# A decoder layer on eight cores: an earlier second bank, taps, sums and down-projection weights moved

## The edit

Six things are moved. The first two late adaLN blocks may use two PSUM banks instead of one. Each of the last 14 GLU units (with two exceptions in their order) is followed by three taps instead of two; so fewer follow k (8 instead of 13 in the third chunk) and q (one behind each of ten chunks). In a step of the attention loop VectorE does the sums after the pieces instead of before them. Rows of a gate come one block later in the list. Weights `("dl", 5)` of the last down projection no longer go through the ring, but into `dwR`, which lies over u2 tiles 4 and 5, which are finished; `gain2`, which lay there, goes to a ring slot. With that the first of the nine tiles is computed like the others, half by half, and not with the last two row blocks of both halves at the end.

```diff
--- before.py
+++ after.py
@@ -58,11 +58,11 @@
         out = []
         for b in range(8):
             out.append(("ada", v, b))
-            if b > 1 and b % 2 == 0:
+            if b > 2 and b % 2 == 1:
                 out.append(("row", v, b // 2 - 1))
-        return out + [("row", v, 3)]
-
-    late = rows(2) + [("ada", v, b) for b in range(8) for v in (3, 4)] + rows(5)
+        return out
+
+    late = rows(2) + [("ada", v, 0) for v in (3, 4)] + [("row", 2, 3)] + [("ada", v, b) for b in range(1, 8) for v in (3, 4)] + rows(5) + [("row", 5, 3)]
     conv = [("conv", i8, c, h) for i8 in CORD for c in range(3) for h in range(2)]
     steps = [late[0:2], conv[0:2]]
     late, conv = late[2:], conv[2:]
@@ -114,7 +114,7 @@
     out += [("wo", k) for k in (3, 6, 7)]
     for th in range(3):
         out += [("gu", j) for j in range(*FT[th])]
-        out += [("dn", th, n, h) for n in range(4) for h in range(2)] if th < 2 else [("dl", k) for k in (1, 2, 5)]
+        out += [("dn", th, n, h) for n in range(4) for h in range(2)] if th < 2 else [("dl", k) for k in (1, 2)]
     return out
 
 
@@ -244,7 +244,7 @@
         pe_done, act_done, dve_done = flag("pe_done"), flag("act_done"), flag("dve_done")
         ring_in = [landed(f"ring{i}_in") for i in range(NRING)]
         wo_in = {k: landed(f"wo{k}_in") for k in (0, 1, 2, 4, 5)}
-        dx_in, du_in, dv_in = landed("dx_in"), landed("du_in"), landed("dv_in")
+        dx_in, du_in, dv_in, dw_in = landed("dx_in"), landed("du_in"), landed("dv_in"), landed("dw_in")
         c_in, b_in, g0_in = landed("c_in"), landed("b_in"), landed("g0_in")
         const_in, ident_in, mask_in, rope_in = landed("const_in"), landed("ident_in"), landed("mask_in"), landed("rope_in")
         state_in, cache_in = landed("state_in"), landed("cache_in")
@@ -362,7 +362,8 @@
         dxR = place("dxR", [128, 4096], BF16, UT + 27648)
         duR = place("duR", [128, 4096], BF16, YO)
         dvR = place("dvR", [128, 4096], BF16, YO + 8192)
-        gain2 = place("gain2", [128, D], F32, YO + 16384)
+        dwR = place("dwR", [128, 4096], BF16, YO + 16384)
+        gain2 = place("gain2", [128, D], F32, RING + 8192 * (SLOT[("gu", 42)] % NRING))
         bias2 = place("bias2", [128, D], F32, YO + 24576)
         junk = place("junk", [128, D], BF16, YO + 32768)
         tmp2 = place("tmp2", [128, D], F32, RING + 8192 * (SLOT[("gu", 43)] % NRING))
@@ -407,13 +408,6 @@
                     pool.wait_ge(pe_done, ("gate", 15))
                     for k in (4, 5):
                         wo_in[k].up(e.dma_start(out=woR[k][:], in_=wo[k]), "all")
-                if key == ("dl", 5):
-                    pool.wait_ge(pe_done, ("gu", 42, 0, 1))
-                    pool.wait_ge(pe_done, ("gu", 43, 0, 1))
-                    du_in.up(e.dma_start(out=duR[:], in_=w5[19]), "all")
-                    pool.wait_ge(pe_done, ("gu", 42, 1, 1))
-                    pool.wait_ge(pe_done, ("gu", 43, 1, 1))
-                    dv_in.up(e.dma_start(out=dvR[:], in_=w5[20]), "all")
                 load(*key)
                 if key == ("ada", 0, 6):
                     g0_in.up(e.dma_start(out=g0R[:], in_=w1[0]), "all")
@@ -435,6 +429,13 @@
                 if key == ("gu", 36):
                     pool.wait_ge(pe_done, ("down", 1))
                     dx_in.up(e.dma_start(out=dxR[:], in_=w5[16]), "all")
+            pool.wait_ge(pe_done, ("gu", 42, 0, 1))
+            pool.wait_ge(pe_done, ("gu", 43, 0, 1))
+            du_in.up(e.dma_start(out=duR[:], in_=w5[19]), "all")
+            pool.wait_ge(pe_done, ("gu", 42, 1, 1))
+            pool.wait_ge(pe_done, ("gu", 43, 1, 1))
+            dv_in.up(e.dma_start(out=dvR[:], in_=w5[20]), "all")
+            dw_in.up(e.dma_start(out=dwR[:], in_=w5[21]), "all")
 
         def sp_program(e):
             sp = Lane(e, None, final)
@@ -505,7 +506,7 @@
             copy_out.up(e.dma_start(out=vwin_s, in_=cachev[:, 8:128, :]))
             copy_out.up(e.dma_start(out=conv_s, in_=stconv[:, 8:30, :]), "all")
             sp.wait_ge(pe_done, ("gu", 43))
-            sp.wait_ge(ring_in[SLOT[("dl", 5)] % NRING], SLOT[("dl", 5)])
+            sp.wait_ge(dw_in, "all")
             lng2_in.up(e.dma_start(out=gain2[:], in_=lngb[2:3, :].broadcast_to([128, D])), "gain")
             sp.wait_ge(lng2_in, "gain")
             lng2_in.up(e.dma_start(out=bias2[:], in_=lngb[3:4, :].broadcast_to([128, D])), "all")
@@ -745,7 +746,7 @@
                 pe_done.up(ins, (*u, h))
 
             for v, b in [a[1:] for a in PRE_A]:
-                ada_cols(v, b, (4,))
+                ada_cols(v, b, (4, 5))
             pe.wait_ge(rope_in, "all")
             pe.wait_ge(mask_in, "all")
             pe.wait_ge(cache_in, "all")
@@ -870,6 +871,9 @@
                                 elif k == 4:
                                     pe.wait_ge(dv_in, "all")
                                     r = dvR
+                                elif k == 5:
+                                    pe.wait_ge(dw_in, "all")
+                                    r = dwR
                                 else:
                                     r = slot("dl", k)
                                 c0 = (kc % 2) * 2048 + n * 512
@@ -880,14 +884,8 @@
                     for t in range(9):
                         pe.wait_ge(dve_done, ("hT", 42, t // 3))
                         pe.wait_ge(dve_done, ("hT", 43, t // 3))
-                        if t == 0:
-                            for n2 in range(2):
-                                last(("dn", 2, n2, t), take2(("dn", 2, n2, t)), range(0, 10), n2, t)
-                            for n2 in range(2):
-                                last(("dn", 2, n2, t), bank[("dn", 2, n2, t)], range(10, 12), n2, t)
-                        else:
-                            for n2 in range(2):
-                                last(("dn", 2, n2, t), take2(("dn", 2, n2, t)), range(0, 12), n2, t)
+                        for n2 in range(2):
+                            last(("dn", 2, n2, t), take2(("dn", 2, n2, t)), range(0, 12), n2, t)
 
         def act_program(e):
             act = Lane(e, act_done, final)
@@ -1187,8 +1185,8 @@
                     if tuple(a) == (1, 0):
                         stat(7)
                     if tuple(a) == (2, 2) or a[0] > 3 or tuple(a) == (3, 2):
-                        tap(2)
-                        taps = taps[2:]
+                        tap(3)
+                        taps = taps[3:]
 
             dve.wait_ge(rope_in, "all")
 
@@ -1209,8 +1207,8 @@
 
             for c, (lo, hi) in enumerate(KCH):
                 rope("k", None, c, lo, hi, kT[:, 0, lo:hi], kT[:, 1, lo:hi], c == 2)
-                tap(1 if c < 2 else 13)
-                taps = taps[1 if c < 2 else 13:]
+                tap(1 if c < 2 else 8)
+                taps = taps[1 if c < 2 else 8:]
             def diagonal(i8, h):
                 lo, hi = (0, 16) if h == 0 else (16, 31)
                 at = CORD.index(i8)
@@ -1224,8 +1222,9 @@
             for i in range(4):
                 for c, (lo, hi) in enumerate(CH):
                     rope("q", i, c, lo, hi, qT[:, 2 * i, lo - 128:hi - 128], qT[:, 2 * i + 1, lo - 128:hi - 128], False)
-                    tap(1 + (c + i) % 2 if i < 3 else 2)
-                    taps = taps[1 + (c + i) % 2 if i < 3 else 2:]
+                    if i < 3 or c == 0:
+                        tap(1)
+                        taps = taps[1:]
                 if i == 1:
                     dve.wait_ge(ident_in, "ident")
                     dve.wait_ge(kv_out, "all")
@@ -1295,9 +1294,7 @@
                     biggest(n + 1)
                 if n > 0:
                     turned_o(n - 1)
-                for i8, c in older:
-                    sums(i8, c)
-                older, later = later, []
+                ready, older, later = older, later, []
                 for kind, *a in PIECES[n]:
                     if kind == "row":
                         u = ("row", *a)
@@ -1317,6 +1314,8 @@
                             diagonal(CORD[CORD.index(i8) + 1], h)
                         if h == 1:
                             later.append((i8, c))
+                for i8, c in ready:
+                    sums(i8, c)
             norm(NU - 1)
             for i8, c in older + later:
                 sums(i8, c)
```

## What the kernel has to compute

```python
mod = jnp.dot(jax.nn.silu(c), w_ada) + b_ada
sh1, sc1, g1, sh2, sc2, g2 = jnp.split(mod[:, None, :], 6, axis=-1)
u = layer_norm(x) * (1 + sc1) + sh1
q, k, v, glu_a, glu_b, gate_a, gate_b = jnp.split(jnp.dot(u, w_in), SPLITS, axis=-1)
q, k = rope(q, pos), rope(k, pos)
attn = attend(q, k, v, sinks)                       # window 128
glu = glu_a * jax.nn.sigmoid(glu_b)
conv = jax.nn.silu(layer_norm(causal_depthwise(glu, w_dw, b_dw)))   # 31 taps, 1024 channels
merged = jax.nn.sigmoid(gate_a) * (attn @ w_br_attn) + jax.nn.sigmoid(gate_b) * (conv @ w_br_conv)
x = layer_norm(ALPHA * x + g1 * (merged @ w_out), ln1_gain, ln1_bias)
u2 = layer_norm(x) * (1 + sc2) + sh2
h = jax.nn.silu(u2 @ w_ffn_gate) * (u2 @ w_ffn_up)                   # hidden 5632
x = layer_norm(ALPHA * x + g2 * (h @ w_ffn_down), ln2_gain, ln2_bias)
```

## Baseline

| what | value |
|---|---|
| profiled execution | 2215.53 us, span of the slowest core 2214.0 us |
| spans of the eight cores | 2206.5 to 2214.0 us |
| TensorE busy | 2020.7 us (91% of the span) |
| VectorE busy | 886.1 us (40%) |
| TensorE, largest single waits | 19.88 us at 399.94 us of the span; 19.6 us on weights in the start stage |
| DMA, mean | 108 GB/s |

### One profiled run, no edit

The page is one execution under the profiler, slowest core; times in us unless marked ns, Lnnn a source line. Parts: engine busy times, 40 slices in busy tenths (PEclk is TensorE's granted clock), DMA queues, the critical chain, the costliest instruction groups (busy, mean ns, idle before and its releaser), DMA issues.

```text
span 2214.0 us, 34246 instructions; the slowest of 8 cores (2206.5 to 2214.0 us)
## 1 busy us (share of the span) xinstructions
PE 2020.7 (91%) x14196; PEld 1185.3 (54%) x14196; DVE 886.1 (40%) x1576; ACT 428.2 (19%) x755; POOL 89.0 (4%) x171
## 2 busy tenths in 40 slices
PE   1277998689899999999998999999999999999997
PEld 1244565556665666665445666544666654566643
DVE  1424899576647212214883111233111124311178
ACT  1312000245545111110564000000000000000012
POOL 1000000000000000000000000000000000000000
PEclk9998999799999999999999999999999999999999
DMA  9995844559952347339335645332475424453432
GB/s 184 206 192 102 131 69 75 83 105 171 171 106 64 58 81 134 73 58 209 146 121 114 129 119 153 77 68 53 89 134 98 77 39 76 77 95 67 88 113 114
DMA packets 36263, 238.95 MB, mean 108 GB/s; under 512 B 4904, under 2 KB 7464, under 8 KB 8496
## 3 DMA queue, kind: packets, MB, share of 16 engines
q0 software_dynamic: 24944, 171.60, 44.3%
q1 hardware_dynamic: 11168, 65.17, 9.1%
HBM read 388.02 MB, written 25.70 MB: 187 GB/s over the span
## 4 chain that ended last, share of the span: by engine, by line
PE 74%; DVE 13%; DMA 6%; issue 3%; ACT 3%; DVEq 0%; SPq 0%; ACTq 0%; POOLq 0%
PE quad L559 57%; PE quad L641 5%; DMA xs<-xin 5%; PE quad L740 4%; PE quad L823 4%; DVE Y L1172 2%; DVE tW L1357 1%; DMA ring<-wa 1%; PE quad L569 1%; DVE XR L1475 1%; ACT mergedT L1036 1%; DVE tmp L1466 1%; PE quad L696 1%; DVE stats L1096 1%; DVE Y L1337 1%
## 5 line engine op out<-in xcount | busy, mean ns | idle before, releaser
L559 PE MATMUL quad<-mergedT,ring 128*128 128x384 bf16 x4224 | 689.2, 326 | 7.4 <-ACT mergedT L1036 6.0
L559 PEld LDWEIGHTS quad<-mergedT,ring 128*128 128x128 bf16 x4224 | 413.6, 98 | 282.3 <-issue 10.0
L559 PE MATMUL quad<-uT,ring 128*128 128x384 bf16 x1536 | 252.1, 326 | 0.0
L559 PE MATMUL quad<-ring,hT 128*128 128x512 bf16 x1152 | 249.0, 379 | 0.0
L559 PEld LDWEIGHTS quad<-uT,ring 128*128 128x128 bf16 x1536 | 150.2, 98 | 99.6 <-issue 0.4
L641 PE MATMUL quad<-uT,ring 128*128 128x384 bf16 (+2 forms) x1152 | 194.8, 332 | 1.4 <-DMA ring<-w 1.4
L559 PEld LDWEIGHTS quad<-ring,hT 128*128 128x128 bf16 x1152 | 112.7, 98 | 135.7
L1436 DVE TENSOR_TENSOR hT<-quad,tA 128x384 bf16<-128x384 f32 x66 | 36.8, 558 | 305.9 <-PE quad L559 299.2
L641 PEld LDWEIGHTS quad<-uT,ring 128*128 128x128 bf16 x1152 | 113.1, 98 | 81.9 <-issue 4.2
L1436 DVE TENSOR_TENSOR hT<-quad,tB 128x384 bf16<-128x384 f32 x66 | 36.8, 558 | 298.4 <-PE quad L559 298.4
L1059 ACT ACTIVATE tA<-quad 128x384 f32<-128x384 f32 x66 | 32.5, 492 | 550.0 <-PE quad L559 550.0
(11 more groups left out here) (192 smaller groups left out, 1914.4 us busy)
## 6 DMA issues: line engine op xcount, KB each, us to landing
ring<-w POOLq DMA_DIRECT2D x76, 1024.0 KB, 10.3
ring<-wa POOLq DMA_DIRECT2D x48, 1024.0 KB, 16.1
ring<-wgt POOLq DMA_DIRECT2D x16, 1024.0 KB, 10.2
xs<-xin SPq DMA_DIRECT2D x10, 1024.0 KB, 14.7
XS<-xin SPq DMA_DIRECT2D x9, 1024.0 KB, 4.8
x1D<-XS SPq DMA_DIRECT2D x9, 1024.0 KB, 4.3
XR<-x1D SPq DMA_DIRECT2D x9, 1024.0 KB, 6.0
ring<-wbr POOLq DMA_DIRECT2D x8, 1024.0 KB, 8.6
```

The source lines that it names most:

```text
L559: ins = e.matmul(out, lhsT=lhsT, rhs=rhs, start=(i == 0), stop=(i == len(pairs) - 1))
```

## A guess before measuring

The prediction took VectorE to set the pace before attention. Gains of 12 to 13 us there, 1 us in the attention loop and 1 us at the end made about 15 us, giving 2206 us, range 2196 to 2217 us.

## On the chip

Run time stayed within half a per cent, up by 0.4%.

The changed kernel takes 1.004 times the time of the kernel before, with a 95% interval of 1.0029 to 1.0051. The median of its runs is 2228.4 us, against 2219.9 us. The profiled execution of the changed kernel took 2227.14 us, and its slowest core spans 2225.6 us (core 4; the cores lie between 2218.9 and 2225.6). Times in this and the following sections are medians of the runs in which no die was slowed down as a whole, and a stage is the difference of the two times, each a median over the eight cores of one profiled execution, at which it begins and ends.

What follows compares the result with a forecast made beforehand.

Steps and rivals of the forecast that it cites:

- The first term: Ahead of attention: taps moved into VectorE's idle time and a second bank for adaLN blocks gain 12 to 13 us.
- The other two: In the attention loop and at the end of the kernel: a gain of 1 us each.
- the second alone: In the attention loop: additions ahead of the sums shorten some bank waits but push the sums against the normalisation; 1 us gain.
- I give it 1 us: In the attention loop: the gain set for shorter bank waits against sums pushed towards the normalisation, 1 us.
- the strongest way to the other side: In the attention loop: 24 sums of about 1.1 us all fall on the chain, 26 us lost against 13 won, 2234 us.
- 15.6 us of idle time: Ahead of attention: VectorE's waits of 11.2 and 4.4 us while TensorE is full, nearly all filled by moved taps.
- less 4 at the start: Ahead of attention: about 4 us of VectorE's idle time, before the first GLU units, is not filled.
- less 2 of stalls: Ahead of attention: 2 us taken off the gain for stalls in k and v.
- plus 1 for the second bank: Ahead of attention: with the taps moved, the second bank also hides its own 1 us.
- 2 us to win at best: At the end: VectorE's second product waits for TensorE until about 2115.7 us, against 2117.7 before, so at most 2 us gain.
- less if the third block lands late: At the end: a late third weight block makes the gain less than 2 us; 1 us was forecast.

## Looking back

### Why the prediction was wrong

The forecast was a gain of 15 us from three terms: 12 to 13 us ahead of attention, 1 us in the attention loop, 1 us at the end. Measured was a loss of 8.5 us (2228.4 us against 2219.9). The first term was right in its mechanism and near in size. The other two had the wrong sign, and the second alone turned the result.

**The main cause: the sums in front of the normalisation, +19.4 us.** In a step of the attention loop VectorE used to add up the finished convolution blocks right after its attention work, and then waited for TensorE's adaLN blocks. The change moved this work behind the blocks, where the value product is already done and the normalisation is what TensorE waits for next. The attention loop went from 237.2 to 256.6 us. With only the sums put back it took 237.2 us and the kernel 0.9958 of the time before; with only the sums moved, in the kernel before, it took 258.2 us and the kernel 1.0114. Both directions give nearly the same size (19.4 and 21.0 us), so nothing else in the change has a part in it that shows.

The failed step is "I give it 1 us" for the loop. It weighed a few short waits of TensorE for an adaLN bank against a push on the normalisation, guessed that they nearly cancel, and priced neither. The rows to price both were at hand. In the loop of the kernel before, TensorE's waits for adaLN copies come to 6.6 us on core 4, and that bounds the gain; they were still 6.6 us after the change, so nothing of it came. The sums are 24 pairs, 21 of 1.11 us and three of 0.71, together 25.4 us; the timeline of VectorE shows them ahead of idle time, and the normalisation directly behind an adaLN copy. The prediction named just this as the strongest way to the other side, with 26 us and 2234 us for the kernel, and left it outside its range, which ended at 2217. Measured were 19 to 21 us.

Of the 19.4 us about 14.6 are TensorE's idle time (29.2 to 43.7 us on the median core), and about 4.7 are the same matmuls taking longer (208.2 to 212.9 us busy), at a granted clock of 0.92 instead of 0.93 on average; with the sums put back they took 207.5 us at 0.94, so both parts hang on the sums.

Two places of the sums can be told apart. With them one place later, behind the normalisation and ahead of the next row maximum, the loop took 244.9 us and TensorE's wait for the normalised output fell from 16.1 us (18.9 with the steps of the sample rows) to 3.4 us: 11.7 us were the normalisation. The remaining 7.7 us are taken to go with the maximum, which is argued and not shown: ScalarE still waited 19.3 us for it (9.6 in the kernel before), and TensorE's wait for ScalarE's exponentials rose from 2.3 to 6.7 us. ScalarE's long waits for a free square buffer, up to 7.0 us, do not explain the 19.4 us: a third buffer more than halved them and the loop still took 255.4 us. Whether they have a part in the 7.7 us was not tried.

The Trainium skill, page "TensorE: Matmul & The Clock Gate", section "Architectural detail: the array is 16× 32×32, not 1× 128×128", says that VectorE and ScalarE take their instructions strictly in order. The trace agrees: the value product ended near 446.3 us, and the normalisation that needed it started at 448.0, behind four instructions that TensorE had no use for at that moment. ScalarE did wait for one of them, 5.2 us, in one of the waits for a square buffer.

**Ahead of attention: right in mechanism, near in size.** The forecast was that 14 taps (24 us of VectorE's work) moved to idle time bring the first scores 12 to 13 us earlier, with about 2 us of stalls in k and v. Its terms as they stand (15.6 us of idle time, less 4 at the start, less 2 of stalls, plus 1 for the second bank) give 10.6, so part of the agreement is luck. The first scores came 10.5 us earlier in the profiled execution of the change, and 13.7 to 14.6 us earlier in four other runs that keep the taps and the banks (385.5 to 386.4 against 400.1). TensorE's wait before the loop fell from 19.9 to 5.5 us, and v waited up to 2.2 us for banks. VectorE's idle time between 221 and 332 us fell from 15.6 to 5.5 us on core 1, so about 10 us were filled against the forecast 11.6. That only VectorE's idle time counts, and not the 24 us of moved work, was the right reasoning. What the taps and the second bank gave each was not tried apart.

**The end: wrong sign, 3.1 us lost for 1 us forecast.** The forecast had the second half of the first tile as the limit, 2 us to win at best, "less if the third block lands late". It priced the lateness as a smaller gain, when it was a loss. The third block was issued directly behind the second and landed 15.4 us after its issue, where it took 10.0 us in the kernel before. Counted from the first matmul of the stage it landed at 6.0 us, hardly other than before (5.6). But the new order of the first tile needs it after 2.1 us, and the old one after 8.6. TensorE waited 4.0 us for it. Then it ran 5.5 us at the lower clock, as these windows of core 4 show, three of the changed kernel (the second one; the clock is the column behind POOL) and one of the kernel before:

```profile
2112.00:2118.00 6.00, 1.99 (x10) 0.72 (x8) 0.49 (x1) 0.00 (x0) 0.00 (x0) 0.92 0.76 150
2118.00:2123.50 5.50, 5.50 (x14) 1.93 (x15) 0.00 (x0) 0.00 (x0) 0.00 (x0) 0.50 0.51 191
2123.50:2130.00 6.50, 6.45 (x30) 2.94 (x30) 3.10 (x4) 0.00 (x0) 0.00 (x0) 0.97 0.46 161
...
2104.00:2109.50 5.50, 5.50 (x27) 2.51 (x26) 1.71 (x2) 0.00 (x0) 0.00 (x0) 1.00 0.50 198
```

So 14 matmuls ran in the 5.5 us where the kernel before, at the full clock, has 27. VectorE, which is nearly full from there to the end, started that much later. With the sums and the end put back, the last stage took 108.7 us and the kernel 2201.7 us, against 111.7 and 2205.7 with the sums back alone. How much of the 3 us is the clock, two cores of the kernel with the sums back alone tell: they waited 2.0 and 2.5 us for the block, kept a granted clock of 1.00, and their last stage took 109.3 and 109.7 us. The other six waited 2.6 to 4.5 us, ran the next 2 us at a granted clock of 0.50 to 0.79, and took 111.4 to 114.3. So about 2 of the 3 us go with the lower clock, an estimate from these eight cores of one execution.

The Trainium skill, page "TensorE: Matmul & The Clock Gate", section "What's actually happening", says that TensorE's clock has two levels, 1.2 and 2.4 GHz, and that idleness brings it down. The trace agrees with the levels: the granted clock of 0.50 is the lower of the two, and it came after a wait of 4.0 us.

### What to carry to other kernels

Work on an in-order engine costs what it delays, so look in the timeline at what stands directly behind its old and its new place: ahead of a wait it was free, and ahead of a result that others need it cost 19.4 to 21.0 us of its 25.4. An order change in a loop is priced by its duration times its steps, for what it may win and for what it may cost, before the two are weighed; that there is something on either side is no reason to call the sum zero. Where transfers are issued one behind the other into freed space, the last one's landing has to be reckoned with the others in flight, and compared with the moment at which it is first needed; for a late block, using it last, as the kernel before did, covered the landing without a wait.

### What the runs showed that was not expected

- Of the 25.4 us of sums 19.4 to 21.0 us reached the time of the loop, although VectorE was busy for only 152 of its 256 us. A share of 60% said nothing about whether a place in its order is free.
- A wait of 4.0 us cost more than itself: on core 4 the granted clock stayed at 0.50 for 5.5 us behind it, with 14 matmuls where the kernel before has 27 in as long a window.
- A 1 MB block issued 0.5 us behind another one took 15.4 us to land (14.0 to 15.4 on the eight cores); issued 5.3 us behind its predecessor, the last block of the kernel before took 10.0 us. Issued 9.4 us ahead of the stage instead of 4.4, it landed no sooner in the stage.
